# Conditioning slabs in the first feed-forward stage: summed over the contraction by VectorE, turned into columns by products with ones

## The chip, the core and the metric

The kernel runs on one core of one Trainium2 chip. A core has TensorE (PE in the profile; its loading of weights is PEld), VectorE (DVE), ScalarE (ACT), GpSimd (POOL), SyncE (SP, which here only issues transfers) and 16 DMA engines. The metric is the device time of one execution in microseconds (us). Before the change three runs took 2188.81, 2189.91 and 2192.29 us.

## The reference

Two layers over 512 latent and 256 context tokens of 1024 channels, all in 32-bit floats. Each layer is a token mixer (layer 0: a gated linear recurrence in both directions, layer 1: a state-space mixer) and a SwiGLU feed-forward block. A conditioning vector decides six vectors per layer and kind of token (shift, scale and gate, for the mixer and for the feed-forward block):

```python
silu_c = jax.nn.silu(c)
silu_cc = jax.nn.silu(c_ctx)[None]
for i in range(DEPTH):
    mod_l = jnp.split((silu_c @ ada_w[i] + ada_b[i])[:, None], 6, axis=-1)
    mod_c = jnp.split((silu_cc @ ada_w[i] + ada_b[i])[:, None], 6, axis=-1)
    ...
    x_lat = x_lat + g_l * y_lat
    x_lat = x_lat + g2_l * swiglu(rmsnorm(x_lat, norm_w[i, 1]) * (1 + sc2_l) + sh2_l,
                                  ffn_w_in[i], ffn_w_out[i])
```

`ada_w[i]` is 1024 x 6144, so both products with it are a matrix of two rows times a large matrix. The change is about a part of that product for layer 1: 20 of its pieces of 256 columns ("slabs").

## The kernel before, in words

Channels lie on the 128 partitions in 8 blocks, tokens along the free dimension. Every product with a weight matrix goes by panels of 128 output columns. SP loads a panel (`raw`), ACT rounds it (`whi`, line 295), DVE takes the remainder (`wlo`, line 299), and PE multiplies three times per block (line 312): whi with hhi, whi with hlo, wlo with hhi. With 768 tokens these are two halves of 384, so one product of 8 blocks is 48 matmuls. Two buffers hold raw, two whi and wlo, and two slots of PSUM (`G`) the results. All five engines run their own program and meet by semaphores: `pan` counts products that are done, `hi` and `lo` the two parts of the weights, `took0` and `took1` say that a slot has been read. A product needs its `lo` and the slot's `took`; ACT's `whi` for panel n + 2 needs product n done.

The feed-forward stage of layer 0 has two halves of 11 rounds. A round is a gate product and an up product; ACT takes Silu of the gate (`act`), DVE multiplies it by the up product (`mid`), and the pair `mhi` and `mlo` is kept for the products of the way down, 8 in each half. The very first round is peeled for PE: `product_pair` runs gate and up together, 3 blocks apart and half by half, while the normalized tokens (`hhi`, `hlo`) still come tile by tile from ACT and DVE. The last round of each half is peeled too. SP, DVE and ACT have the first round inside their loop.

The slabs for layer 1 are made along the way. In the rounds that carry one (the first, 9 more in the first half, 10 in the second) SP loads 1024 x 256 of `ada_w[1]` into `adaf` (line 408), once the product that last read it is done. Behind the gate product PE multiplies the slab by both conditioning columns (`csil`), in four strips of the array at a time, 16 products (line 421). That leaves rows in a spare part of the gate's slot. ACT copies these to `mrow1` (line 1088). Behind the up product PE turns them into columns with two products with `pick` (line 427), and DVE adds the bias and writes them to `mods` (line 447).

What sets the order around the change is the code's own order on each engine and the semaphores. On SP a round is: panel of gate, panel of up, slab. On DVE a round is: wlo of the next gate panel, wlo of the next up panel, `mods`, `mid`, `mlo`. On PE the entry of the stage is bound to `hlo`, the last of which DVE makes just ahead of its feed-forward loop.

Of the kernel before, what the change touches and what calls it, by code (L numbers as in the profile page):

```python
# [25 lines left out]
P = 128  # L26
# [103 lines left out]
def memory(nc):  # L130

    m, m_at = {}, {}
    base, limit = 16512, 229344

    def run(at, *items):
        for name, shape, *dt in items:
            dt = dt[0] if dt else F32
            n = 2 if dt == BF16 else 4
            for d in shape[1:]:
                n *= d  # L140
            end = at + (n + 31) // 32 * 32
            assert end <= limit, (name, end)
            m_at[name] = at
            m[name] = nc.alloc_sbuf_tensor_at(name, list(shape), dt, offset=at)
            at = end
        return at

    R = run(base,
            ("ident", (P, P)), ("ones", (P, 1)), ("mhalf", (P, 8)), ("carry", (P, 1)), ("csil", (P, KT, 2)), ("pick", (P, 2)),
            ("colA", (P, 97)), ("colB", (P, 96)), ("colC", (P, 120)), ("mods", (P, 2, 48, 2)), ("afac", (P, 2, 2, KT, 2)),  # L150
            ("stat", (P, 8)), ("rstd", (P, 8)), ("lb", (P, 2, HEADS)), ("oml", (P, 2, HEADS)),
            ("segm", (P, T)), ("mask0", (P, NBLK, CH), I32), ("mask1", (P, NBLK, CH), I32),
            *[(f"raw{i}", (P, FH, P)) for i in (0, 1)],
            *[(f"w{w}{i}", (P, FH, P), F32R) for i in (0, 1) for w in ("hi", "lo")],
            ("hhi", (P, KT, T), F32R), ("hlo", (P, KT, T), F32R))
    W = 4 * T
    N = limit - 4 * W
    run(N, *[(f"{n}{i}", (P, T)) for n in ("sq", "hn") for i in (0, 1)])

    assert run(R, ("x0", (P, KT, T)), ("xin", (P, NBLK, D)), ("ada0", (P, KT, 512)), ("ada1", (P, KT, 512)),  # L160
               ("rowA", (97, P)), ("rowB", (96, P)), ("rowC", (120, P)), ("rowD", (48, P)), ("arow0", (P, 512)), ("arow1", (P, 512)),
               ("colD", (P, 2, 3, HEADS)),
               ("lbt", (P, 2, HEADS)), ("lbe", (P, 2, 3, HEADS)),
               ("sqx0", (P, D)), ("sqx1", (P, D)), ("xsum", (P, 8))) <= N
    for w in ("hi", "lo"):
        run(m_at["h" + w], (f"ada{w}", (P, KT, 512)))

    run(R, ("og", (P, HEADS, T)),
        *[(f"{n}{d}", (P, T)) for n in ("kr", "qr", "qe", "kd", "th", "lf", "cum", "gs") for d in (0, 1)],
        *[(n, (P, T)) for n in ("qs", "vT", "osb")], ("osum", (P, 8)),  # L170
        *[(n, (P, NBLK, P)) for n in ("vtm", "kdtm0", "kdtm1")],
        *[(n, (P, NBLK, CH)) for n in ("att0", "att1")], ("attS", (P, NBLK, P)),
        *[(f"sin{d}", (P, NCH, P)) for d in (0, 1)], *[(f"gl{d}", (P, NCH)) for d in (0, 1)],
        ("adaw", (P, KT, SLAB)))
    at_raw = m_at["raw0"] + 4 * KT * P
    run(at_raw, ("mrow0", (P, SLAB)))

    assert run(R, ("mhi", (P, FH, T), F32R), ("x1", (P, KT, T)), ("mlo", (P, FH, T), F32R),
               ("act0", (P, T)), ("mid0", (P, T)), ("mrow1", (P, SLAB)), ("adaf", (P, KT, SLAB))) <= N
    run(m_at["xin"], *[(f"hna{i}", (P, T)) for i in (0, 1)])  # L180
    run(m_at["mlo"], ("sqb0", (P, T)), ("sqb1", (P, T)), ("sumb", (P, T)))

    run(R, *[(n, (2 * NH, NBLK)) for n in ("cl", "dtb", "aneg")], ("dt", (2 * NH, T)), ("cumS", (2 * NH, T)),
        *[(n, (P, NBLK, 2 * NH)) for n in ("shiftT", "wT", "ecT", "dec")],
        ("sel", (P, 2 * HPG), F32R), ("identb", (P, P), BF16), ("neg0", (P, NLAT), BF16), ("neg1", (P, NLAT), BF16), ("dsk", (P, NH // 2)), ("dall", (P, NH)),
        ("z", (P, 2, GT, NLAT)), ("xpad0", (P, T + 8)), ("xpad1", (P, T + 8)), ("acc", (P, T + 2)),
        ("bfm", (P, T)), ("cfm", (P, T)), ("xfm", (P, GT, T)), ("btm", (P, NBLK, P)), ("xtm", (P, NBLK, GW)),
        ("cb", (P, NLAT)), *[(f"e{d}{i}", (P, NLAT)) for d in (0, 1) for i in (0, 1)],
        ("wx0", (P, GW)), ("wx1", (P, GW)), ("st0", (P, GW)), ("st1", (P, GW)),
        ("sc0", (P, GW)), ("sc1", (P, GW)), ("yb", (P, GT, NLAT)), ("ytm", (P, LBLK, GW)),  # L190
        ("cuts", (P, NLAT), F32R))
    run(m_at["yb"], *[(n, (2 * NH, T)) for n in ("dzt", "dza", "dze", "dln", "dt2")])
    run(m_at["yb"], ("yblo", (P, GT, NLAT), F32R))
    run(m_at["ytm"], ("ybhi", (P, GT, NLAT), F32R))
    run(m_at["z"], ("y3hi", (P, GT, NLAT), F32R))
    for w in ("hi", "lo"):
        assert run(m_at["h" + w], ("y" + w, (P, (GROUPS - 1) * GT, NLAT), F32R)) <= m_at["h" + w] + KT * W

    run(m_at["hhi"], ("ofin", (P, LBLK, D)))
    return m  # L200


def program(nc, x, c, ctx_x, c_ctx, ada_w, ada_b, norm_w, ffn_w_in, ffn_w_out, final_norm_w, hg_w_in, hg_lb,
            hg_norm_w, hg_w_out, ssm_w_in, ssm_conv_w, ssm_conv_b, ssm_dt_bias, ssm_a_log, ssm_d, ssm_norm_w,
            ssm_w_out, out):
    with ExitStack() as ctx:
# [7 lines left out]
        x_park0 = nc.dram_tensor("x_park0", (P, KT, T), F32, kind="Internal").ap()  # L214
        y_park = [nc.dram_tensor(f"y_park_{w}", (P, (GROUPS - 1) * GT, NLAT), F32R, kind="Internal").ap() for w in ("hi", "lo")]

        names = """clear rows xin0 xin1 xin2 xin3 xin4 xin5 adain slab0 slab1 slab2 slab3 raw0 raw1 small parked0 back0 back0q mrow parked1 back1 yout yin0 yin1 yin2 outd
            ident cols tpe tdve ada arows modev afac csil lbs hi lo pan took0 took1
            x sq sqd part gat ssum stat rstd rbc hn hhi hlo
            sig lf cum dif ex kd qk vtm kdtm step cp att sf sb osq osr osn turned og0 osp_hi osp_lo  # L220
# [94 lines left out]
                                    stop=(last and k == kt - 1 and i == 2))  # L315
            return ins

        def product_end(pe, tl, ins, rows=None, turn=None, at="adaw", copied=None):
            if rows is not None:
                ins = slab_rows(pe, tl, rows, at)  # L320
            if turn is not None:
                prev = tl + (-1)
                if copied is None:
                    pe.wait_ge(took[prev.slot], prev.turn + 1)
                else:
                    pe.wait_ge(s["mrow"], copied)
                ins = slab_turn(pe, tl, turn)
            ins.then_inc(s["pan"], 1)

        def product(pe, pn, tl, rhi, rlo, kt, segs, k_base=0, first=True, last=True, need=None,  # L330
                    rows=None, turn=None, between=None, at="adaw", copied=None):

            product_begin(pe, pn, tl, first)
            for k in range(kt):
# [2 lines left out]
                ins = product_block(pe, pn, tl, rhi, rlo, k, kt, segs, k_base, first, last)  # L337
                if between is not None:
                    between(k)
            product_end(pe, tl, ins, rows, turn, at, copied)  # L340

        def product_ending(pe, N, pns, tls, rhi, rlo, kt, segs, need, k_base=(0, 0), rows=None, turn=None, used=None):

# [28 lines left out]

        SUMS_AT, SPREAD_AT = 4, 10

        def product_pair(pe, N, pn, tl, segs, rows=None, turn=None, at="adaw"):


            product_begin(pe, pn, tl)
            for e in (0, 1):
                for k in range(KT + LAG):  # L380
# [7 lines left out]
                    if k == KT - 1:  # L388
                        if e:
                            product_end(pe, tl, ins)  # L390
                        elif rows is not None:
                            slab_rows(pe, tl, rows, at)
                    if k == LAG and e == 0:
                        product_begin(pe, pn + 1, tl + 1)
                    if k >= LAG:
                        ins = product_block(pe, pn + 1, tl + 1, m["hhi"], m["hlo"], k - LAG, KT, segs, half=e, apart=False)
            product_end(pe, tl + 1, ins, turn=turn)

        LAG = 3
        STREAM = {1: 3, 2: 4, 3: 2, 4: 4}  # L400
# [28 lines left out]
        def slab_turn(pe, tl, row):  # L429
            for b in (0, 1):  # L430
                ins = turned(pe, spare(tl.slot, 0)[:, 2 * b:2 * b + 2], block(row[:, :], b))
            return ins

        def slab_rows_of(slot):
# [622 lines left out]
        def ffn_tensor(pe, l, segs):  # L1057
            def gate_up(pn, tl, i, cnt, ahead, hf):
                peeled = isinstance(i, int)
                slab = l == 0 and not peeled  # L1060
                product(pe, pn, tl, m["hhi"], m["hlo"], KT, segs,
                        rows=i + (SL_F0 + hf * (FH - 1)) if slab else None, at="adaf")
                product(pe, pn + 1, tl + 1, m["hhi"], m["hlo"], KT, segs,
                        turn=m["mrow1"] if slab else None)

            def begin(pn, tl):
                slab = l == 0
                product_pair(pe, 1 + 2 * l, pn, tl, segs, rows=SL_F0 if slab else None,
                             turn=m["mrow1"] if slab else None, at="adaf")

            def down(pn, tl, j, ahead, hf):
                product(pe, pn, tl, m["mhi"], m["mlo"], FH, segs,
# [8 lines left out]
        def ffn_scalar(act, l, segs):  # L1081
            nt = segs[-1][0] + segs[-1][1]

            def gate_up(pn, tl, i, cnt, ahead, hf):
                split_hi(act, pn + 2, ahead)
                ins = act.activation(as_halves(m["act0"][:, 0:nt], nt), g_tokens(tl.slot, nt), ACT.Silu)
                if l == 0 and not isinstance(i, int):
                    ins = act.activation(in_row(m["mrow1"]), slab_rows_of(tl.slot), ACT.Copy)
                ins.then_inc(took[tl.slot], 1)
                split_hi(act, pn + 3, ahead)  # L1090
                up = tl + 1
# [11 lines left out]
        def ffn_vector(dve, l, segs):  # L1103
            nt = segs[-1][0] + segs[-1][1]

            def gate_up(pn, tl, i, cnt, ahead, hf):
                split_lo(dve, pn + 2, ahead)
                split_lo(dve, pn + 3, ahead)
                up = tl + 1
                dve.wait_ge(took[tl.slot], tl.turn + 1)  # L1110
# [36 lines left out]
        def ffn_sync(sp, l):  # L1147
            w_in, w_out = ffn_w_in[l], ffn_w_out[l]

            def gate_up(pn, tl, i, cnt, ahead, hf):  # L1150
                load_panel(sp, pn, cols_of(w_in, i * P + hf * FH * P), KT)
                load_panel(sp, pn + 1, cols_of(w_in, i * P + (FFN + hf * FH * P)), KT)
                if l == 0 and not isinstance(i, int):
                    slab_load(sp, 1, i * SLAB + (SL_F0 - SL_HGO + hf * (FH - 1)) * SLAB, pn + (-2), to="adaf")

            def down(pn, tl, j, ahead, hf):
                load_panel(sp, pn, cols_of(w_out[hf * FH * P:(hf + 1) * FH * P, :], j * P), FH)
# [919 lines left out]
        def _(dve):  # L2077
# [72 lines left out]
            factors(dve, 0, 1)  # L2150
            ending_dve(dve, 1, SEGS, 0, 2, True, row=m["mrow0"])
            norm_dve(dve, m["x1"], 1, SEGS, 0, 1, lambda v: ended_dve(dve, 1, SEGS, 0, 2, True, v, slab=KT - 2))
            ffn_vector(dve, 0, SEGS)
            l1_vector(dve)

# [68 lines left out]
```

## Time and profile before

| what | us |
|---|---|
| median of three runs | 2189.91 |
| the profiled execution | 2191.29 |
| its span in the trace | 2189.6 |
| PE busy | 2103.0 (96%) |
| PE's weight loads busy | 1877.8 (86%) |
| DVE busy | 1088.5 (50%) |
| ACT busy | 832.1 (38%) |
| strips on `adaf`, PE, 640 passes of 0.272 | 21.1, in part four at a time |

The span is the time from the first to the last instruction that the trace holds; the execution's own time is 1.7 us more. Busy times of engines overlap, so a sum of them says nothing; what counts is the chain of work that ended last. A 32-bit product shows as two passes, each with a weight load and a matmul, and matmuls are pipelined: one that lasts 0.33 us starts 0.17 us after the one ahead of it. The first feed-forward stage runs from about 600 to 1200 us of the span.

### The profile page before, as it was taken

How to read it: one execution, taken by the hardware profiler on the slowest of the kernel's cores; microseconds unless marked ns; L12 is line 12 of the kernel's file. 1: busy time of each engine (PE TensorE's matmuls, PEld its weight loads, DVE VectorE, ACT ScalarE, POOL GpSimd, SP SyncE). 2: the span in 40 equal slices, each digit the busy share in tenths (PEclk: the TensorE clock that was granted, in tenths of full speed). 3: DMA queues.
4: the chain of work that ended last, by engine and by line, in shares of the span. 5: the costliest groups of instructions: out<-in, count | busy, mean ns of one | idle time of the engine just before them, and what ended most of it. 6: DMA issues, size and time to landing. Idle time of an engine off the chain costs nothing.

```text
span 2189.6 us, 33805 instructions
## 1 busy us (share of the span) xinstructions
PE 2103.0 (96%) x13385; PEld 1877.8 (86%) x13400; DVE 1088.5 (50%) x1602; ACT 832.1 (38%) x1283; POOL 49.9 (2%) x78
## 2 busy tenths in 40 slices
PE   6999999998999999999999979999998999999998
PEld 4899999998989999999999867787875787888887
DVE  6655655556452222222223776787777644333334
ACT  3544433343232221122212543848483425522222
POOL 1000000000000000000000100000001000000000
PEclk8999999998999999999999889999999999999999
DMA  7422222223333322233321221121215232332331
GB/s 272 162 80 81 66 88 78 87 68 106 116 98 114 115 87 71 89 115 115 97 71 46 87 67 30 49 86 48 86 48 192 77 96 77 96 113 81 98 109 69
DMA packets 297512, 204.42 MB, mean 93 GB/s; under 512 B 5012, under 2 KB 289037, under 8 KB 295629
## 3 DMA queue, kind: packets, MB, share of 16 engines
q1 hardware_dynamic: 293965, 180.03, 27.1%
q0 software_dynamic: 3456, 23.09, 2.8%
q8 instruction: 68, 1.11, 0.2%
q14 instruction: 23, 0.19, 0.0%
HBM read 189.47 MB, written 13.63 MB: 93 GB/s over the span
## 4 chain that ended last, share of the span: by engine, by line
PE 84%; DVE 6%; ACT 6%; issue 2%; DMA 2%; SPq 0%; ACTq 0%; POOL 0%; DVEq 0%; POOLq 0%
PE G L312 71%; PE G L421 2%; ACT e L1418 1%; PE S L775 1%; PE S L1543 1%; DVE acc L1574 1%; PE S L746 1%; PE S L1539 1%; ACT whi L295 1%; DVE hn L647 1%; DVE hlo L656 1%; DMA adalo<-in_ada_w_dram 1%; DMA ylo<-y_park_lo 1%; DVE wlo L299 1%; PE S L770 1%
## 5 line engine op out<-in xcount | busy, mean ns | idle before, releaser
L312 PE MATMUL G<-hhi,whi 128*128 128x384 f32 (+2 forms) x2336 | 725.9, 369 | 26.1 <-DVE hlo L656 18.0
L312 PE MATMUL G<-hhi,wlo 128*128 128x384 f32 (+2 forms) x2336 | 680.3, 349 | 0.0
L312 PE MATMUL G<-hlo,whi 128*128 128x384 f32 (+2 forms) x2336 | 679.6, 349 | 0.0
L299 DVE TENSOR_TENSOR wlo<-raw,whi 128x1024 fp32r<-128x1024 f32 (+1 forms) x225 | 288.6, 1283 | 767.5 <-ACT whi L295 767.1
L295 ACT ACTIVATE whi<-raw 128x1024 fp32r<-128x1024 f32 (+1 forms) x225 | 249.1, 1107 | 942.1 <-PE G L312 465.5
L312 PEld LDWEIGHTS G<-hhi,whi 128*128 128x128 f32 x2336 | 422.2, 190 | 92.0 <-issue 38.0
L312 PEld LDWEIGHTS G<-hhi,wlo 128*128 128x128 f32 x2336 | 432.0, 190 | 20.3
L312 PEld LDWEIGHTS G<-hlo,whi 128*128 128x128 f32 x2336 | 432.7, 190 | 17.7
L312 PE MATMUL G<-mhi,whi 128*128 128x384 f32 (+2 forms) x550 | 165.6, 346 | 0.0
L312 PE MATMUL G<-mhi,wlo 128*128 128x384 f32 (+2 forms) x550 | 165.2, 345 | 0.0
L312 PE MATMUL G<-mlo,whi 128*128 128x384 f32 (+2 forms) x550 | 165.2, 345 | 0.0
L1574 DVE SCALAR_TENSOR_TENSOR acc<-xpad,colC,acc 128x770 f32<-128x770 f32 (+1 forms) x96 | 93.6, 975 | 33.0 <-ACT acc L1450 25.7
L312 PEld LDWEIGHTS G<-mlo,whi 128*128 128x128 f32 x550 | 101.2, 188 | 6.1
L312 PEld LDWEIGHTS G<-mhi,whi 128*128 128x128 f32 x550 | 101.2, 188 | 6.1
L312 PEld LDWEIGHTS G<-mhi,wlo 128*128 128x128 f32 x550 | 101.1, 188 | 6.0
L627 POOL TENSOR_TENSOR rstd<-stat,mhalf 128x6 f32<-128x6 f32 (+3 forms) x21 | 27.6, 1316 | 2011.2 <-DVE stat L622 2011.2
L1418 ACT ACTIVATE e<-S,shiftT 128x128 f32<-128x128 f32 x256 | 69.8, 394 | 8.2 <-PE S L1729 8.0
L1093 ACT ACTIVATE mhi<-mid 128x768 f32 (+3 forms) x44 | 32.5, 740 | 95.7 <-DVE mid L1113 95.7
L1144 DVE SCALAR_TENSOR_TENSOR x<-G,mods,x 128x384 f32 (+7 forms) x99 | 49.2, 534 | 20.1 <-PE G L312 18.6
L1117 DVE TENSOR_TENSOR mlo<-mid,mhi 128x768 f32 (+3 forms) x44 | 36.3, 825 | 44.2 <-ACT mhi L1093 44.2
L928 DVE SCALAR_TENSOR_TENSOR sin<-sin,gl,S 128x128 f32<-128x128 f32 x160 | 54.9, 348 | 6.7 <-PE S L746 1.6
L580 ACT ACTIVATE hhi<-hn,mods 128x128 fp32r<-128x128 f32 (+2 forms) x64 | 30.2, 504 | 42.9 <-DVE hn L647 42.9
(288 smaller groups left out, 2093.1 us busy)
## 6 DMA issues: line engine op xcount, KB each, us to landing
raw<-in_ffn_w_in_dram SPq DMA_DIRECT2D x88, 512.0 KB, 3.6
raw<-in_ffn_w_out_dram SPq DMA_DIRECT2D x32, 704.0 KB, 4.4
raw<-in_ssm_w_in_dram SPq DMA_DIRECT2D x41, 512.0 KB, 3.6
raw<-in_hg_w_in_dram SPq DMA_DIRECT2D x40, 512.0 KB, 3.7
adaw<-in_ada_w_dram SPq DMA_DIRECT2D x20, 1024.0 KB, 5.3
adaf<-in_ada_w_dram SPq DMA_DIRECT2D x20, 1024.0 KB, 5.0
raw<-in_ssm_w_out_dram SPq DMA_DIRECT2D x16, 512.0 KB, 3.9
ada<-in_ada_w_dram SPq DMA_DIRECT2D x2, 2048.0 KB, 13.1
```

The source lines that it names most:

```text
L295: act.activation(whi[pn.slot][:, 0:kt, :], raw[pn.slot][:, 0:kt, :], ACT.Copy).then_inc(s["hi"], 1)
L299: dve.tensor_tensor(wlo[pn.slot][:, 0:kt, :], raw[pn.slot][:, 0:kt, :], f32(whi[pn.slot][:, 0:kt, :]), ALU.subtract).then_inc(s["lo"], 1)
L312: ins = pe.matmul(G[:, tl.slot, g0:g0 + n], w[pn.slot][:, k, :], r[:, k_base + k, t0:t0 + n], start=(first and k == 0 and i == 0), stop=(l ...
L421: ins = pe.matmul(to[o:o + 2, :], m["csil"][:, k, :], w[:, k, :], start=(k < STRIPS), stop=(k >= KT - STRIPS))
L580: ins = act.activation(m["hhi"][:, k, t0:t0 + n], hn_of(N, v)[:, t0:t0 + n], ACT.Identity, bias=mod(l, 3 * i, k, g))
L627: pool.tensor_tensor(m["rstd"][:, b0:b1], m["stat"][:, b0:b1], m["mhalf"][:, b0:b1], ALU.pow)\
L928: dve.scalar_tensor_tensor(to, sin[d][:, cc, :], gl[d][:, cc:cc + 1], new, ALU.mult, ALU.add).then_inc(own, 1)
L1093: act.activation(m["mhi"][:, bass.ds(i, 1), 0:nt].rearrange("p a t -> p (a t)"), m["mid0"][:, 0:nt], ACT.Copy).then_inc(s["mhi"], 1)
L1117: dve.tensor_tensor(m["mlo"][:, bass.ds(i, 1), 0:nt].rearrange("p a t -> p (a t)"), m["mid0"][:, 0:nt], f32(m["mhi"][:, bass.ds(i, 1), 0:n ...
L1144: ins = dve.scalar_tensor_tensor(xj, G[:, tl.slot, g0:g0 + n], gate, xj, ALU.mult, ALU.add)
L1418: ins = act.activation(block(m[f"e{d}{r}"][:, :], b), block(S[:, d, :], b), ACT.Exp, bias=m["shiftT"][:, b, bass.ds(q * HPG + (d * NH + hh ...
L1574: dve.scalar_tensor_tensor(m["acc"][:, 0:n], xpad[ci % 2][:, k:k + n], m["colC"][:, bass.ds(conv_tile(kind, i, g) + k * CONV_TILES, 1)], m ...
```

## The change

The slab is no longer multiplied by PE. DVE makes, for each of the two conditioning columns, a sum over the 8 blocks of the contraction: block times its factor per partition, added up into `asum0` and `asum1` (128 x 256 each). That is 16 instructions, each with a semaphore `asumd` for the next in the same total. What is left is the sum over partitions: PE multiplies the two totals by a column of ones, for two blocks of 128 columns, four products behind the up product, which give the columns at once. ACT's copy and `mrow1` go. SP loads a slab once the sums of the previous one are done; for the first slab DVE adds one to `asumd` with a small memset (`tick`) behind its normalization. The totals lie where `sq0` lies. The slabs of the other stages keep the old way.

```diff
-               ("act0", (P, T)), ("mid0", (P, T)), ("mrow1", (P, SLAB)), ("adaf", (P, KT, SLAB))) <= N
+               ("act0", (P, T)), ("mid0", (P, T)), ("adaf", (P, KT, SLAB))) <= N
+    run(m_at["sq0"], *[(f"asum{c}", (P, SLAB)) for c in (0, 1)], ("tick", (P, 1)))
 ...
+            if sums is not None:
+                ins = slab_columns_of(pe, tl, sums)
             ins.then_inc(s["pan"], 1)
 ...
+        def slab_sums(dve, a, pn):
+            dve.wait_ge(s["adain"], (a + SL_F0) * 16 + 16)
+            dve.wait_ge(s["pan"], pn.n + 1)
+            for k in range(KT):
+                for c_ in (0, 1):
+                    total, w, f = m[f"asum{c_}"][:, :], m["adaf"][:, k, :], m["csil"][:, k, c_:c_ + 1]
+                    if k == 0:
+                        ins = dve.tensor_scalar(total, w, f, None, ALU.mult)
+                    else:
+                        dve.wait_ge(s["asumd"], a * (2 * KT) + (2 * (k - 1) + c_ + 2))
+                        ins = dve.scalar_tensor_tensor(total, w, f, total, ALU.mult, ALU.add)
+                    ins.then_inc(s["asumd"], 1)
+
+        def slab_columns_of(pe, tl, a):
+            pe.wait_ge(s["asumd"], a * (2 * KT) + (2 * KT + 1))
+            for b in (0, 1):
+                for c_ in (0, 1):
+                    ins = pe.matmul(spare(tl.slot, 0)[:, 2 * b + c_:2 * b + c_ + 1], block(m[f"asum{c_}"][:, :], b),
+                                    ones[:, :], start=True, stop=True)
             return ins
 ...
-                product(pe, pn, tl, m["hhi"], m["hlo"], KT, segs,
-                        rows=i + (SL_F0 + hf * (FH - 1)) if slab else None, at="adaf")
+                product(pe, pn, tl, m["hhi"], m["hlo"], KT, segs)
                 product(pe, pn + 1, tl + 1, m["hhi"], m["hlo"], KT, segs,
-                        turn=m["mrow1"] if slab else None)
+                        sums=i + hf * (FH - 1) if slab else None)
 ...
-                if l == 0 and not isinstance(i, int):
-                    ins = act.activation(in_row(m["mrow1"]), slab_rows_of(tl.slot), ACT.Copy)
                 ins.then_inc(took[tl.slot], 1)
 ...
                 split_lo(dve, pn + 2, ahead)
+                if l == 0 and not isinstance(i, int):
+                    slab_sums(dve, i + hf * (FH - 1), pn)
                 split_lo(dve, pn + 3, ahead)
 ...
                 if l == 0 and not isinstance(i, int):
-                    slab_load(sp, 1, i * SLAB + (SL_F0 - SL_HGO + hf * (FH - 1)) * SLAB, pn + (-2), to="adaf")
+                    a = i + hf * (FH - 1)
+                    sp.wait_ge(s["asumd"], a * (2 * KT) + 1)
+                    slab_load(sp, 1, a * SLAB + (SL_F0 - SL_HGO) * SLAB, pn + (-2), to="adaf")
 ...
             norm_dve(dve, m["x1"], 1, SEGS, 0, 1, lambda v: ended_dve(dve, 1, SEGS, 0, 2, True, v, slab=KT - 2))
+            dve.memset(m["tick"][:, :], 0.0).then_inc(s["asumd"], 1)
             ffn_vector(dve, 0, SEGS)
```

The order of instructions on PE in the loop of the first half, before: the end of the gate product and the slab's strips.

```order
L312 MATMUL G<-hlo,whi_69 128x384 x2
L312 MATMUL G<-hhi,wlo_70 128x384 x2
L411 ISA
L421 MATMUL G<-adaf,csil 2x128 [waits s_adain]
L421 MATMUL G<-adaf,csil 2x128 x15
L303 REGISTER_ALU
L312 MATMUL G<-hhi,whi_71 128x384 [waits s_took1,s_lo]
```

On the same engine now: the end of the up product in that loop and the loop's branch (`ones` and `asum` are the column of ones and the totals).

```order
L313 MATMUL G<-hlo,whi_71 128x384 x2
L313 MATMUL G<-hhi,wlo_72 128x384 x2
L451 ISA
L454 MATMUL G<-ones,asum_129 128x1 [waits s_asumd]
L454 MATMUL G<-ones,asum_130 128x1
L454 MATMUL G<-ones,asum_129 128x1
L454 MATMUL G<-ones,asum_130 128x1
L1068 REGISTER_ALU
L1068 COMPARE_AND_BRANCH
```

The strips are gone behind the gate product, and the four products with ones stand where the two turning products stood.

DVE at the end of the normalization and the start of its feed-forward loop, before.

```order
L656 SCALAR_TENSOR_TENSOR hlo<-hn_78,mods,hhi 128x256
L1044 UNCONDITIONAL_BRANCH
L1044 ISA
L299 TENSOR_TENSOR wlo_70<-raw_67,whi_69 128x1024 [waits s_hi]
L298 REGISTER_ALU
L299 TENSOR_TENSOR wlo_72<-raw_68,whi_71 128x1024 [waits s_hi]
```

DVE at the same place now (the last two rows come six more times in the loop for each total).

```order
L680 SCALAR_TENSOR_TENSOR hlo<-hn_78,mods,hhi 128x256
L2177 MEMSET tick 128x1
L1068 UNCONDITIONAL_BRANCH
L1068 ISA
L300 TENSOR_TENSOR wlo_70<-raw_67,whi_69 128x1024 [waits s_hi]
L438 ISA
L439 REGISTER_ALU [waits s_adain]
L444 TENSOR_SCALAR asum_129<-adaf,csil 128x256 [waits s_pan]
L444 TENSOR_SCALAR asum_130<-adaf,csil 128x256
L446 ISA
L447 SCALAR_TENSOR_TENSOR asum_129<-adaf,csil,asum_129 128x256 [waits s_asumd]
```

The mark stands ahead of the loop, and the 16 sums stand between the two wlo of a round.

SP in the same loop, before: the up panel and the slab.

```order
L289 DMA raw_68<-in_ffn_w_in_dram 128x8x128
L408 ISA [waits s_pan]
L408 DMA adaf<-in_ada_w_dram 128x8x256
L1044 REGISTER_ALU
L1044 COMPARE_AND_BRANCH
```

SP at the same place now.

```order
L290 DMA raw_68<-in_ffn_w_in_dram 128x8x128
L1177 ISA
L409 ISA [waits s_pan,s_asumd]
L409 DMA adaf<-in_ada_w_dram 128x8x256
L1068 REGISTER_ALU
L1068 COMPARE_AND_BRANCH
```

No transfer has moved in SP's order; the slab's load waits for `asumd` as well, and the loads of the next round stand behind it.

## Rows read from the trace of the kernel before

**Rows 1.** The page's part on the chain that ended last, by engine.

```profile
PE 84%; DVE 6%; ACT 6%; issue 2%; DMA 2%; SPq 0%; ACTq 0%; POOL 0%; DVEq 0%; POOLq 0%
```

**Rows 2.** The chain in order of time: start us, us, what.

```profile
652.10 8.52 PE G L312 x48
660.97 8.43 PE G L312 x48
670.38 8.53 PE G L312 x48
...
807.21 116.59 PE G L312 x672
```

**Rows 3.** Timeline of PE at 606 us: start, us, engine, line, operation.

```profile
606.38 0.77 PE L592 MATMUL S<-ones,sumb 128*128 128x1 f32 x6
607.01 0.42 PE L312 MATMUL G<-hhi,whi 128*128 128x384 f32 x1
607.27 0.34 PE L312 MATMUL G<-hlo,whi 128*128 128x384 f32 x1
```

**Rows 4.** Timeline, three places: DVE; ACT and DVE; PE and ACT.

```profile
662.10 1.22 DVE L299 TENSOR_TENSOR wlo<-raw,whi 128x1024 fp32r<-128x1024 f32 x1 [7.61 <-ACT whi L295]
663.24 0.15 DVE L447 TENSOR_TENSOR mods<-G,colB 128x4 f32 x1
...
780.13 1.06 ACT L295 ACTIVATE whi<-raw 128x1024 fp32r<-128x1024 f32 x1 [5.23 <-PE G L421]
...
781.22 1.23 DVE L299 TENSOR_TENSOR wlo<-raw,whi 128x1024 fp32r<-128x1024 f32 x1 [5.20 <-ACT whi L295]
...
815.47 0.51 PE L312 MATMUL G<-hhi,whi 128*128 128x384 f32 x2
815.73 1.38 ACT L295 ACTIVATE whi<-raw 128x1408 fp32r<-128x1408 f32 x1 [4.27 <-PE G L312]
```

**Rows 5.** Groups of DVE by form (busy, mean ns), then its timeline at two places.

```profile
L1144 DVE SCALAR_TENSOR_TENSOR x<-G,mods,x 128x384 f32 x18 | 11.0, 611 | 0.0
L1144 DVE SCALAR_TENSOR_TENSOR x<-G,mods,x 128x256 f32 x18 | 8.5, 475 | 0.0
L983 DVE TENSOR_SCALAR lf<-th 128x768 f32<-128x768 f32 x16 | 8.2, 553 | 0.0
...
559.74 1.26 DVE L1144 SCALAR_TENSOR_TENSOR x<-G,mods,x 128x384 f32 x3
...
1398.44 1.02 DVE L1574 SCALAR_TENSOR_TENSOR acc<-xpad,colC,acc 128x770 f32<-128x770 f32 x1 [1.83 <-ACT acc L1450]
1399.61 3.35 DVE L1574 SCALAR_TENSOR_TENSOR acc<-xpad,colC,acc 128x770 f32<-128x770 f32 x3 [0.15 <-DVE acc L1574]
```

**Rows 6.** Timeline of the stage's entry, then issues: count, KB, median us to landing.

```profile
611.93 6.76 SPq L289 DMA_DIRECT2D raw<-in_ffn_w_in_dram  x2
...
638.29 0.75 DVE L656 SCALAR_TENSOR_TENSOR hlo<-hn,mods,hhi 128x128 fp32r<-128x128 f32 x2 [0.21 <-ACT hhi L580]
...
640.00 1.06 ACT L295 ACTIVATE whi<-raw 128x1024 fp32r<-128x1024 f32 x1 [1.74 <-PE G L312]
...
642.08 0.61 PE L427 MATMUL G<-pick,mrow 128*128 128x2 f32 x4
...
642.55 0.59 PE L312 MATMUL G<-hhi,whi 128*128 128x384 f32 x2
...
raw<-in_ffn_w_in_dram SPq DMA_DIRECT2D x88, 512.0 KB, 3.6
...
adaf<-in_ada_w_dram SPq DMA_DIRECT2D x20, 1024.0 KB, 5.0
```

**Rows 7.** Windows: us, busy of PE, PEld, DVE, ACT, POOL, then PE's clock, DMA.

```profile
517.00:524.00 7.00, 1.94 (x13) 1.67 (x14) 6.47 (x19) 4.68 (x7) 0.00 (x0) 0.64 0.59 213
524.00:532.00 8.00, 8.00 (x42) 5.56 (x43) 6.77 (x11) 0.00 (x0) 0.00 (x0) 0.50 0.00 0
...
621.00:625.00 4.00, 4.00 (x18) 4.00 (x17) 2.98 (x6) 1.23 (x2) 0.85 (x1) 0.57 0.07 21
```

More of the change, by code:

```diff
@@ L215, in program @@
         y_park = [nc.dram_tensor(f"y_park_{w}", (P, (GROUPS - 1) * GT, NLAT), F32R, kind="Internal").ap() for w in ("hi", "lo")]
-        names = """clear rows xin0 xin1 xin2 xin3 xin4 xin5 adain slab0 slab1 slab2 slab3 raw0 raw1 small parked0 back0 back0q mrow parked1 back1 yout yin0 yin1 yin2 outd
+        names = """clear rows xin0 xin1 xin2 xin3 xin4 xin5 adain slab0 slab1 slab2 slab3 raw0 raw1 small parked0 back0 back0q mrow asum asumd parked1 back1 yout yin0 yin1 yin2 outd
             ident cols tpe tdve ada arows modev afac csil lbs hi lo pan took0 took1
@@ L316, in product_block, with product_end @@
             return ins
-        def product_end(pe, tl, ins, rows=None, turn=None, at="adaw", copied=None):
+        def product_end(pe, tl, ins, rows=None, turn=None, at="adaw", copied=None, sums=None):
             if rows is not None:
@@ L327, in product_end @@
                 ins = slab_turn(pe, tl, turn)
+            if sums is not None:
+                ins = slab_columns_of(pe, tl, sums)
             ins.then_inc(s["pan"], 1)
         def product(pe, pn, tl, rhi, rlo, kt, segs, k_base=0, first=True, last=True, need=None,
-                    rows=None, turn=None, between=None, at="adaw", copied=None):
+                    rows=None, turn=None, between=None, at="adaw", copied=None, sums=None):
             product_begin(pe, pn, tl, first)
@@ L339, in product @@
                     between(k)
-            product_end(pe, tl, ins, rows, turn, at, copied)
+            product_end(pe, tl, ins, rows, turn, at, copied, sums)
         def product_ending(pe, N, pns, tls, rhi, rlo, kt, segs, need, k_base=(0, 0), rows=None, turn=None, used=None):
@@ L373, in program, with product_pair @@
         SUMS_AT, SPREAD_AT = 4, 10
-        def product_pair(pe, N, pn, tl, segs, rows=None, turn=None, at="adaw"):
+        def product_pair(pe, N, pn, tl, segs, sums=None):
             product_begin(pe, pn, tl)
@@ L390, in product_pair @@
                             product_end(pe, tl, ins)
-                        elif rows is not None:
-                            slab_rows(pe, tl, rows, at)
                     if k == LAG and e == 0:
@@ L396, in product_pair @@
                         ins = product_block(pe, pn + 1, tl + 1, m["hhi"], m["hlo"], k - LAG, KT, segs, half=e, apart=False)
-            product_end(pe, tl + 1, ins, turn=turn)
+            product_end(pe, tl + 1, ins, sums=sums)
         LAG = 3
@@ L431, in slab_turn @@
                 ins = turned(pe, spare(tl.slot, 0)[:, 2 * b:2 * b + 2], block(row[:, :], b))
+            return ins
+        def slab_sums(dve, a, pn):
[16 more added lines that the diff above has]
+                                    ones[:, :], start=True, stop=True)
             return ins
@@ L1060, in gate_up @@
                 slab = l == 0 and not peeled
-                product(pe, pn, tl, m["hhi"], m["hlo"], KT, segs,
-                        rows=i + (SL_F0 + hf * (FH - 1)) if slab else None, at="adaf")
+                product(pe, pn, tl, m["hhi"], m["hlo"], KT, segs)
                 product(pe, pn + 1, tl + 1, m["hhi"], m["hlo"], KT, segs,
-                        turn=m["mrow1"] if slab else None)
+                        sums=i + hf * (FH - 1) if slab else None)
             def begin(pn, tl):
                 slab = l == 0
-                product_pair(pe, 1 + 2 * l, pn, tl, segs, rows=SL_F0 if slab else None,
-                             turn=m["mrow1"] if slab else None, at="adaf")
+                product_pair(pe, 1 + 2 * l, pn, tl, segs, sums=0 if slab else None)
             def down(pn, tl, j, ahead, hf):
```

## The prediction

> **What bounds the kernel now.** I read the chain of waits first: TensorE (PE) holds 84% of the time that ends last, VectorE (DVE) 6% and ScalarE (ACT) 6% [rows 1]. Then I followed the same chain through the first feed-forward stage, where it is all PE. One round of the stage's loop is a gate product and an up product of 48 matmuls each. The reader should see that up products start at 652.10 and 670.38 and a gate product at 660.97, so a round takes 18.28 us, while 672 matmuls with nothing between them take 116.59 us, 8.33 us for 48 [rows 2]. Two bare products are 16.66 us; the remaining 1.62 us are the two places at which the slab's own matmuls stand: 660.97 - 652.10 - 8.33 = 0.54 us behind the up product (the two that turn the rows), and 1.08 us behind the gate product (16 products with the slab's strips). So PE's work there is on the path in full, and any of it that goes is time gained. Last I looked at what DVE and ACT do in a round and when, since the change puts a wait of PE on DVE, and at the entry into the stage, where the path is not PE alone.
>
> **What goes from PE.** 20 slabs are made in this stage: one in the peeled pair of products that opens it, 9 in the loop of the first half, 10 in the loop of the second. In the 19 loop rounds 1.62 us go. In the opening pair nothing goes with the strips: they stand where PE then waits for the last tiles of hlo, so PE only waits longer. ACT's copy of the rows (20 times) goes too, at no price either way: ACT has waited for PE.
>
> **What comes to PE.** Four products with the column of ones behind each up product. The nearest row is the sum over squares, three products with the same ones: they fill 606.38 to 607.01, and the matmul behind them is 0.26 us ahead of its follower where 0.17 is usual [rows 3]. They show as six passes, so 0.105 us a pass, and the four new ones are eight: 0.84 + 0.09 = 0.93 us. From the turn's four passes, 0.54 us, one gets 0.54 + 4 x 0.105 = 0.96. Behind a wait they start with an empty pipeline: in the opening pair, at the end of waits, the turn's four passes took 642.55 - 642.08 = 0.47 us, 0.05 over four of 0.105 [rows 6]. I take 1.03 us where PE has waited.
>
> **Does PE wait for the sums?** This is the term that decides the loop. All times are from F, the start of the up product. The gate product's end releases ACT's whi at F + 0.26 (815.47 to 815.73), wlo follows 1.09 later (780.13 to 781.22), and DVE's next instruction 1.14 later (662.10 to 663.24) [rows 4]: the sums begin at F + 2.49. They are 16 instructions of 128x256. The three gated additions are pieces of 384, 128 and 256 columns; together they take 1.26 us, the last lasts 0.475, so the third starts 0.785 after the first. That is two steps, of 384 and 128 columns; their mean, 0.39, is the step of 256, though one lasts 0.475 [rows 5]: they overlap. 13 steps of 0.39 and the last's 0.475 make 5.55. The two that only multiply are cheaper: 768 columns in 0.553 us; I take 0.25 us each (bounds: 0.2, and 0.39 as for the others). In all 6.05 us, so the sums end at F + 8.54 and PE can start on them at F + 8.6. PE is there at F + 8.33. It waits about 0.3 us, and the place costs 0.3 + 1.03 = 1.33 us instead of 1.62. Gain 0.29 x 19 = 5.5 us. The two totals take turns, so each instruction waits for the one before the last, which has ended long before; only if each waited for its own predecessor would the step be that of the convolution, (3.35 - 1.02) / 2 = 1.165 for 1.02 us of work, 0.145 on top: 0.62 here [rows 5]. Bounds of the loop: no wait at all gives 0.69 x 19 = 13.1 us gained, steps of 0.42 and dear multiplications nothing gained.
>
> The rule of the Trainium skill that speaks against the change is in "VectorE: DVE Perf Modes", section "The DRAIN you can't avoid": the next vector instruction starts only once the pipe is empty. By it each step would be the whole 0.475. The section "Two Vector instructions with no wait between them" limits it to held ones and lets others start earlier, with which the 1.26 us of the three additions [rows 5] agree.
>
> Behind the waiting PE stand the loop's branch and the next gate product; behind the sums on DVE stand wlo of the next up panel, the columns' copy and the gate-times-up product, none of which is due before F + 8.33 + 8.33. SP now waits for the previous sums before it loads a slab, and the next panel's load is queued behind that: issued near F + 8.8 instead of F + 2.4, due at F + 18.3. 5.0 + 1.4 us of transfer fit, with some 3 us to spare.
>
> **The entry into the stage.** The wait that the first slab's load gets is for a first mark that DVE gives behind its last hlo: 638.29 + 0.75 = 639.04, the mark at about 639.05 [rows 6]. Before, the slab was in place long before its products, and the panels F0+2 and F0+3 (the stage's third and fourth) were issued at 611.93 and 6.4 us later [rows 6]. Now SP stands at the slab until 639.05; the slab's load goes out near 639.25 and panel F0+2 half a us later. The slab takes 5.0 us to land, half as many bytes take 3.6, so 0.5 MB more are 1.4 us [rows 6]: the panel is there at 639.25 + 5.0 + 1.4 = 645.65, where whi stood at 640.00 in the trace. whi 645.7, wlo 646.8, sums 647.9 to 654.0, PE 654.1, columns done and next product at 655.1 instead of 642.55: 12.5 us lost. If the panel's load were not held up by the slab's, it would land at 643.3 and the loss be 10.2; if the third load shared the engines too, 13.9.
>
> A page that bears on this is "DMA: Bandwidth & Descriptors", section "Queues, rings and completion order": each DMA engine takes its ring's descriptors in order. By it the panel comes last and the 12.5 stand; by the panel's own median landing it would be 10.2. No row here shows two such loads issued together.
>
> Then the clock. PE will have been idle for 12 us. In the trace, after a stretch in which it was busy for 1.94 of 7 us, it stood at a granted clock of 0.50 (1.2 GHz) for 8 us of full work, 4 us lost; after the shorter waits ahead of 621 us it had 0.57 for 4 us, 1.7 lost [rows 7]. I take 4, the nearer row. Entry: 12.5 + 4 = 16.5 us, between 11.9 and 18.
>
> **Sum.** 16.5 - 5.5 = 11 us slower. Against the profiled execution's 2191.3 us (span 2189.6 and 1.7 around it) this is 2202.3; that run is 1.4 above the median of the three, 2189.9, so the median to expect is 2201.
>
> **Rivals.**
> - The sums step by whole durations or more. Steps of 0.475 make them 7.4 us, a place 2.65, 19 x 1.0 = 20 us lost in the loop and 1.3 more at the entry: 38 us, 2228. Steps of 0.62 make about 54 lost in the loop: some 2262. For it: every sum carries a wait with a value from a register. Against it: the wait is for the one before the last, and register work stands between the three additions too.
> - Not slower. One mechanism at one place: the sums are done before PE has finished the up product, so the loop gives its full 13.1 us, against 12 to 16.5 at the entry: 2188.7 to 2193. It decides when the 16 instructions take less than 5.8 us, against my 6.05. For it: only 0.25 us are between. Against it: even then the entry eats it, and a gain of over 0.2% (about what a measurement of this kernel tells from no change) needs an entry near 9 us.
> - The entry costs only the sums: slab and panel are there in time, sums from 642.2 to 648.3, 7 us and little of the clock. Net +2: 2192. Against it: SP's rows in the change, where the slab's load names the sums' semaphore ahead of the panel.
>
> **How the numbers follow.** Forecast 0.72, sums in whole steps 0.10, not slower 0.14, cheap entry 0.04. The likeliest case's own range is 2193 to 2208 (loop gain 0 to 9.5, entry 12 to 17.5). To hold 8 in 10 over all cases: 2191 to 2212. Slower by over 0.2% takes nearly all of the first two cases, less 0.04 for their low edge: 0.78; within 0.2% is most of the other two and that edge: 0.18; faster 0.04.
>
> **What would show it.** Rounds of 18.0 us instead of 18.28 in the chain; a short wait of the ones' products for the sums each round, 0.2 to 0.5 us; sums of 6 us; a first slab load at 639, PE idle from 642 to 654, then some us at a granted clock of 0.50. The forecast is wrong if the loop's waits are over 1 us or none, or if PE is idle at the entry for much less than 10 us.

## The result and the profile after

| what | before | after |
|---|---|---|
| median, us | 2190.69 (6 runs) | 2198.44 (6 runs) |
| profiled execution, us | 2191.29 | 2203.58 |
| its span, us | 2189.6 | 2201.9 |
| PE busy, us | 2103.0 | 2098.1 |
| DVE busy, us | 1088.5 | 1210.1 |
| ACT busy, us | 832.1 | 828.0 |

The change makes the kernel slower: ratio 1.0039, 95% interval 1.0028 to 1.0050, which is 6 to 11 us, or some 0.4%. PE has 5 us less to do, the aim is reached, and the time is still longer. The profiled execution is a long one of its kind, 5.1 us over its median. 5.03 us of its delay are there before the changed stage begins (the last hlo, the low part of the last normalized tile, starts at 643.32 instead of 638.29), in a part that the change does not touch. So in both traces the stage is measured below from that hlo on, not from the start of the span.

The page's chain by engine after the change, which answers to [rows 1]:

```profile
PE 76%; DVE 10%; ACT 7%; issue 6%; DMA 1%; SPq 0%; ACTq 0%; DVEq 0%
```

8 points have gone from PE to others. What PE waited for between 600 and 1120 us (us in total, times, longest):

```profile
PE G L454 <- DVE asum L447: 15.4, 20, 12.4
```

All 20 products with ones wait for the sums, one of them 12.4 us, the 19 others 3.0 us together. The long one is at the entry; the timeline there answers to [rows 6] (start, length, engine, line, operation, idle before and releaser):

```profile
643.32 0.75 DVE L680 SCALAR_TENSOR_TENSOR hlo<-hn,mods,hhi 128x128 fp32r<-128x128 f32 x2 [0.21 <-ACT hhi L604]
644.02 0.06 DVE L2177 MEMSET tick<- 128x1 f32 x1
644.27 0.37 SPq L409 DMA_DIRECT2D adaf<-in_ada_w_dram  x1
645.18 1.69 SPq L290 DMA_DIRECT2D raw<-in_ffn_w_in_dram  x2
651.01 1.06 ACT L296 ACTIVATE whi<-raw 128x1024 fp32r<-128x1024 f32 x1 [7.72 <-DMA raw<-in_ffn_w_in_dram]
...
652.10 1.23 DVE L300 TENSOR_TENSOR wlo<-raw,whi 128x1024 fp32r<-128x1024 f32 x1 [8.02 <-ACT whi L296]
653.25 0.61 DVE L444 TENSOR_SCALAR asum<-adaf,csil 128x256 f32<-128x256 f32 x2
...
659.45 1.87 PE L454 MATMUL G<-ones,asum 128*128 128x1 f32 x8 [12.36 <-DVE asum L447]
...
661.18 0.99 PE L313 MATMUL G<-hhi,whi 128*128 128x384 f32 x2
```

The reader sees one chain from top to bottom: mark, slab's load, panel's load behind it, whi, wlo, sums, products with ones. Before, the next product started 4.26 us behind the start of the last hlo (642.55 - 638.29); now it is 17.86 us. The clock there (windows: us, busy of PE, PEld, DVE, ACT, POOL, PE's clock, DMA), which answers to [rows 7]:

```profile
646.00:652.00 6.00, 1.08 (x7) 0.76 (x5) 0.00 (x0) 0.99 (x2) 0.00 (x0) 0.86 1.03 329
652.00:656.00 4.00, 0.00 (x0) 0.00 (x0) 3.90 (x9) 0.77 (x2) 0.00 (x0) 0.50 0.00 0
656.00:660.00 4.00, 0.55 (x3) 0.55 (x3) 3.40 (x9) 0.00 (x0) 0.00 (x0) 0.50 0.00 0
660.00:664.00 4.00, 4.00 (x16) 4.00 (x16) 1.55 (x3) 1.06 (x1) 0.00 (x0) 0.50 0.80 256
664.00:668.00 4.00, 4.00 (x16) 4.00 (x15) 1.56 (x2) 0.84 (x1) 0.00 (x0) 0.58 0.89 268
```

It fell to 1.2 GHz while PE was idle and stayed there into the next product. The chain in order of time, which answers to [rows 2]:

```profile
661.32 11.31 PE G L313 x48
...
682.15 8.47 PE G L313 x48
...
700.14 8.46 PE G L313 x48
```

The product behind the wait takes 11.31 us instead of 8.43, 2.9 lost. Then the rounds are 700.14 - 682.15 = 17.99 us instead of 18.28. One of them in the timeline, which answers to [rows 4]:

```profile
672.65 1.06 ACT L296 ACTIVATE whi<-raw 128x1024 fp32r<-128x1024 f32 x1 [7.07 <-PE G L313]
...
674.89 0.61 DVE L444 TENSOR_SCALAR asum<-adaf,csil 128x256 f32<-128x256 f32 x2
675.41 5.63 DVE L447 SCALAR_TENSOR_TENSOR asum<-adaf,csil,asum 128x256 f32<-128x256 f32 x14
...
680.43 0.51 PE L313 MATMUL G<-hhi,wlo 128*128 128x384 f32 x2
681.10 1.05 PE L454 MATMUL G<-ones,asum 128*128 128x1 f32 x8 [0.16 <-DVE asum L447]
682.01 0.60 PE L313 MATMUL G<-hhi,whi 128*128 128x384 f32 x2
```

The 16 sums take 681.04 - 674.89 = 6.15 us. The 14 longer ones step by (5.63 - 0.48) / 13 = 0.40 us though each lasts 0.48. PE waits 0.16 us for them; the profile counts this from the end of the last matmul of the up product. Matmuls overlap, so the products with ones could have started earlier than that end; e_six below shows by how much.

### The profile page after: what moved, and what is told of

The parts are those of the page before. It is cut to its first block, busy times and chain, and to the rows that moved or that the text cites. A ratio compares the mean times of both kernels' runs of the same rounds, so it can differ in the third digit from the quotient of the medians.

```text
span 2201.9 us, 33327 instructions
## 1 busy us (share of the span) xinstructions
PE 2098.1 (95%) x12825; PEld 1875.0 (85%) x12840; DVE 1210.1 (55%) x1923; ACT 828.0 (38%) x1263; POOL 51.1 (2%) x78
## 4 chain that ended last, share of the span: by engine, by line
PE 76%; DVE 10%; ACT 7%; issue 6%; DMA 1%; SPq 0%; ACTq 0%; DVEq 0%
PE G L313 62%; DVE asum L447 2%; ACT whi L296 2%; ACT e L1442 1%; PE S L799 1%; PE S L1567 1%; DVE acc L1598 1%; PE S L770 1%; PE G L454 1%; PE S L1563 1%; PE G L422 1%; DVE hn L671 1%; DVE hlo L680 1%; DMA adalo<-in_ada_w_dram 1%; DVE wlo L300 1%
## 5 line engine op out<-in xcount | busy, mean ns | idle before, releaser
L447 DVE SCALAR_TENSOR_TENSOR asum<-adaf,csil,asum 128x256 f32<-128x256 f32 x280 | 112.5, 480 | 0.0
```

What stands on the lines that cost most here:

```text
L447: ins = dve.scalar_tensor_tensor(total, w, f, total, ALU.mult, ALU.add)
```

## The experiments

Medians and intervals are those of runs beside the kernel before on the same chip. The theory is that of the prediction: the entry loses 15 us or so because the first slab's load now waits for the end of the normalization, and the loop gains 0.3 us a round because cheaper products come with a short wait. The rivals are B, the sums cost in the loop too, or the loss at the entry is not from the loads, and C, the new way brings a gain elsewhere that the two terms do not hold. The sizes of the two terms were open too, since the first trace's 10.6 to 11.2 us are more than the 7.8 between the medians.

**c_again: the changed kernel once more.** No edit.

> The changed kernel once more, for a second trace and more runs. In the first trace the entry into the stage cost 16.7 us (PE idle 12.4 us, then slow) and each of 19 rounds was 0.29 us shorter, 11.2 us in all, while the medians are only 7.8 apart. Theory A: both terms come again within 1 us (PE idle at the entry 12 to 13 us, rounds of 17.99 us), and what lacks to 7.8 lies outside the stage, where PE's granted clock falls at another moment. Rival: the entry varies, and this trace shows PE idle there for well under 10 us, with rounds as before.

2199.42 us, ratio 1.0041 (1.0028 to 1.0055). PE's wait at the entry was 12.3 us and the later rounds were again 17.96 to 18.00, so the two places and their waits come again. The whole cost of the entry did not come within the 1 us that theory A allowed. What varied is the clock: in this trace (chain of waits) the product behind the wait took

```profile
656.21 9.77 PE G L313 x48
```

instead of 11.31 us. To sum up the stage I measure from the start of the last hlo to the sum of squares in the next normalization, six passes with ones, in each trace. This timeline row ends the stage before the change (1196.91 - 638.29 = 558.6 us):

```profile
1196.91 0.77 PE L592 MATMUL S<-ones,hn 128*128 128x1 f32 x6
```

and this one after it (1212.54 - 643.32 = 569.2):

```profile
1212.54 0.77 PE L616 MATMUL S<-ones,hn 128*128 128x1 f32 x6
```

In c_again it is 567.5. The stage is longer by 10.6 us in one trace and 8.9 in the other. From there to ACT's first `xpad` in layer 1 it took 43.8 us before, 40.5 in the first trace after and 43.7 in c_again. In the 40.5 the granted clock fell once, in the two others twice, with stretches of 4 us at 0.50, in that second normalization, which has short waits in both kernels. So part of what the medians lack to the stage's loss can be the clock elsewhere. The traces of the other kernels here have 40.5 to 44.0 us for that stretch (e_serial 42.4) without an order that I can name, so this is seen but not proven to be the whole of it.

**e_tick: the first slab's load early.** The mark is given ahead of the normalization.

```diff
+            dve.memset(m["tick"][:, :], 0.0).then_inc(s["asumd"], 1)
             factors(dve, 0, 1)
             ending_dve(dve, 1, SEGS, 0, 2, True, row=m["mrow0"])
             norm_dve(...)
-            dve.memset(m["tick"][:, :], 0.0).then_inc(s["asumd"], 1)
```

> DVE's mark for the first slab's load stands ahead of the normalization instead of behind it, so the first slab and the panels behind it are loaded some 30 us earlier. Theory A (the late load holds the panel, the panel holds whi, wlo and the sums): PE's wait at the entry falls from 12.4 to about 6.1 us (whi at the gate's end, sums from 2.5 us behind it, 6 us long, PE there 2.1 us behind the gate), the slow clock behind it costs 0 to 3 us, the loop is as in the changed kernel; 2190 to 2194 us, 6 to 9 us below the changed kernel. Rival B (the loads are hidden, the loss is in the sums and the products with ones): no change against the changed kernel, 2198.

2192.63 us, 1.0006 (0.9997 to 1.0015) of before, about 6 us under the changed kernel. In its timeline whi no longer waits for a transfer, and PE's wait is halved:

```profile
640.99 1.06 ACT L296 ACTIVATE whi<-raw 128x1024 fp32r<-128x1024 f32 x1 [1.77 <-PE G L313]
...
649.43 1.86 PE L454 MATMUL G<-ones,asum 128*128 128x1 f32 x8 [6.40 <-DVE asum L447]
```

Theory A's 6.1 us are 6.4. Rival B falls. That the loads cost 6 of the 12.4 us is shown; the other 6.4 are the sums: they start at 643.23, 0.2 us behind the end of the peeled up product at 643.04, and take 6.15 us.

**e_oldfirst: the first slab the old way, 19 the new way.** The first round is peeled for all engines.

```diff
-                product_pair(pe, 1 + 2 * l, pn, tl, segs, sums=0 if slab else None)
+                product_pair(pe, 1 + 2 * l, pn, tl, segs, rows=SL_F0 if slab else None,
+                             turn=m["mrow1"] if slab else None, at="adaf")
...
+                if l == 0 and hf == 0 and isinstance(i, int) and i == 0:
+                    ins = act.activation(in_row(m["mrow1"]), slab_rows_of(tl.slot), ACT.Copy)
```

> The first slab goes the old way (strips, copy by ACT, turn), the other 19 by the new one. Theory A: the entry's loss is gone and the 19 rounds keep 0.29 us each: 5.5 us below before, 2185, PE idle at the entry for under 1 us. Rival B: the sums cost in the loop too, and it is not under before. Rival C (what is missing from 11 us is a real gain elsewhere in the changed kernel that comes with the new way): 8 to 9 us below before.

2184.86 us, 0.9969 (0.9958 to 0.9979): 5.8 us under before, expected were 5.5. The products with ones (timeline, two rounds) stand 17.98 us apart:

```profile
663.29 1.05 PE L456 MATMUL G<-ones,asum 128*128 128x1 f32 x8 [0.16 <-DVE asum L449]
...
681.27 1.05 PE L456 MATMUL G<-ones,asum 128*128 128x1 f32 x8 [0.16 <-DVE asum L449]
```

The stage took 1194.71 - 641.89 = 552.8 us, 5.8 less than before. The loop's term is measured and rival B falls: the new way pays in the loop. Rival C's 8 to 9 us are not excluded by the times of this run alone, whose interval is 4.6 to 9.2 us; the next run decides on it.

**e_newfirst: the other half alone.** The first slab the new way, 19 the old way.

```diff
-                if l == 0 and not isinstance(i, int):
-                    slab_sums(dve, i + hf * (FH - 1), pn)
+                if l == 0 and hf == 0 and isinstance(i, int) and i == 0:
+                    slab_sums(dve, 0, pn)
...
+                        rows=i + (SL_F0 + hf * (FH - 1)) if slab else None, at="adaf")
```

> Only the first slab goes the new way, the other 19 the old one. Theory A: the whole entry loss and no gain: 15 to 17 us above before, 2205 to 2208, PE idle at the entry about 12 us, rounds of 18.28 us. Rival C: 12 to 14 us above, as the medians of the changed kernel have it (7.8 + 5.5).

2208.49 us, 1.0082 (1.0068 to 1.0095): 17.8 us over before, between 15 and 21. PE's wait was 12.0 us:

```profile
655.90 1.87 PE L454 MATMUL G<-ones,asum 128*128 128x1 f32 x8 [11.97 <-DVE asum L447]
```

The stage took 14.6 us longer (1213.37 - 640.17 = 573.2), the rounds were 18.28. Theory A has the place and the bulk; 17.8 is above its 15 to 17, which the interval still reaches. Rival C's 12 to 14 us lie below the interval, so C falls. The two halves by medians add up to 17.8 - 5.8 = 12.0 against 7.8 to 8.7 for the whole, by stages to 14.6 - 5.8 = 8.8 against 8.9 and 10.6. The stages add up within the clock's play; for the medians the intervals allow it, and no more can be said.

**e_six: fewer sums.** The sums go over 6 of the 8 blocks; two blocks' part of each slab is left out, so its columns are not the true ones.

```diff
-            for k in range(KT):
+            for k in range(KT - 2):
```

> The sums go over 6 of the 8 blocks only (two blocks' part of the slab is left out), 12 instructions instead of 16, the rest as in the changed kernel. Theory: in the loop PE waits 0.16 us a round for the sums, and four steps of 0.40 us end them 1.6 us sooner, so the wait goes and no more: rounds of 17.7 to 17.85 us instead of 17.98, 2.5 to 5 us in 19 rounds; at the entry the full 1.6 us are saved. 4 to 7 us below the changed kernel. Rival (the sums are not what PE waits for in the loop): rounds stay 17.98, 1.6 us saved at the entry only.

2191.47 us, 1.0000 (0.9988 to 1.0013), 7 us under the changed kernel. In the loop no wait of PE for the sums is left, and the products with ones (timeline, two rounds) stand

```profile
674.94 0.51 PE L313 MATMUL G<-hhi,wlo 128*128 128x384 f32 x2
675.28 0.95 PE L454 MATMUL G<-ones,asum 128*128 128x1 f32 x8
676.09 0.60 PE L313 MATMUL G<-hhi,whi 128*128 128x384 f32 x2
...
692.85 0.95 PE L454 MATMUL G<-ones,asum 128*128 128x1 f32 x8
```

17.57 us apart, a little under the 17.7 that I expected at best. So what shows as a wait of 0.16 us costs 0.41 a round. The rows say where: from the up product's last two matmuls to the products with ones it was 681.10 - 680.43 = 0.67 us in the changed kernel and is 675.28 - 674.94 = 0.34 here, 0.3 less; and the products with ones hold PE for 676.09 - 675.28 = 0.81 us instead of 682.01 - 681.10 = 0.91. The place costs 17.57 - 16.66 = 0.91 us without a wait, 17.98 - 16.66 = 1.32 with one.

**e_serial: every sum waits for its predecessor.**

```diff
-                        dve.wait_ge(s["asumd"], a * (2 * KT) + (2 * (k - 1) + c_ + 2))
+                        dve.wait_ge(s["asumd"], a * (2 * KT) + (2 * (k - 1) + c_ + 3))
```

> Each sum waits for its own predecessor instead of the one before the last. By the convolution's step (0.145 us on top of the duration) the steps are 0.62 us: the 14 sums take 3 us more, PE's wait grows by that in each round: rounds of 20.9 us, 19 x 2.9 = 55 us and 3 at the entry, 58 us above the changed kernel. By 0.035 us on top, as in the convolution outside a loop, steps are 0.51 us: 1.6 us a round, 32 us in all.

2269.43 us (two runs), 1.0354 (1.0333 to 1.0374), 70 us above the changed kernel, more than either size that I gave. The steps were the smaller of the two that I named. DVE's timeline has

```profile
694.42 7.26 DVE L447 SCALAR_TENSOR_TENSOR asum<-adaf,csil,asum 128x256 f32<-128x256 f32 x14
```

(7.26 - 0.485) / 13 = 0.52 us, duration plus 0.035. So the 0.145 of the convolution in [rows 5] is not the price of a wait on the predecessor in these sums. But PE's wait of 1.9 us in each round brings something that I had not priced:

```profile
721.46 1.37 PE L454 MATMUL G<-ones,asum 128*128 128x1 f32 x8 [1.91 <-DVE asum L447]
722.68 0.99 PE L313 MATMUL G<-hhi,whi 128*128 128x384 f32 x2
```

and in the chain the product behind it

```profile
722.82 11.28 PE G L313 x48
```

takes 11.28 us; its neighbours behind the same wait 8.45, 9.8 and 10.0. The granted clock fell (it was 0.69 from 722 to 733 us), though PE was idle for only 1.9 us in each round of 20. A round at full clock was 701.73 to 721.46, 19.73 us, as 1.9 us of waiting make it; others were 21 to 23. Over the stage the clock was 0.93. The longer waits are 19 x 1.75 us in the loop and 1.7 at the entry, 35 us; what is left of the 70 I put down to the clock.

**e_best and e_ahead: the sums where DVE is idle.** A version that should beat both kernels. The sums do not need the gate product to be done. They need their slab, and the last round's products with ones must have read the totals; so they go ahead of the gate's wlo. e_best is this on e_oldfirst, e_ahead on e_tick.

```diff
-            dve.wait_ge(s["pan"], pn.n + 1)
+            dve.wait_ge(s["pan"], pn.n)
...
-                split_lo(dve, pn + 2, ahead)
                 if l == 0 and not isinstance(i, int):
                     slab_sums(dve, i + hf * (FH - 1), pn)
+                split_lo(dve, pn + 2, ahead)
```

> The first slab goes the old way and in the loop the 16 sums stand ahead of the gate's wlo, where DVE is idle, so they start some 4 us sooner. Theory: PE's wait for them is gone, as with 12 sums in place of 16, and nothing else is late: rounds of 17.57 us instead of 18.28, 19 x 0.71 = 13.5 us below before, 2177. Rival (wlo, now behind the sums, comes late, or the sums' own inputs do): rounds of 17.98 or more, 2185 or above.

2175.56 us, 0.9934 (0.9920 to 0.9949): 15.2 us faster than before, 23 faster than the change as made. Its timeline has the sums ahead of wlo and the products with ones with no wait, 17.57 us apart (676.96 and 694.53):

```profile
684.35 5.63 DVE L449 SCALAR_TENSOR_TENSOR asum<-adaf,csil,asum 128x256 f32<-128x256 f32 x14
686.40 1.07 ACT L296 ACTIVATE whi<-raw 128x1024 fp32r<-128x1024 f32 x1 [4.23 <-PE G L313]
...
689.89 1.22 DVE L300 TENSOR_TENSOR wlo<-raw,whi 128x1024 fp32r<-128x1024 f32 x1
...
694.53 0.95 PE L456 MATMUL G<-ones,asum 128*128 128x1 f32 x8
```

wlo starts 3.5 us behind whi instead of 1.1, and PE does not wait for it. The stage is 545.2 us (1183.48 - 638.29), 13.4 less than before, where 13.5 were worked out.

> All 20 slabs by the new way, the mark for the first load ahead of the normalization, the sums ahead of the gate's wlo. At the entry the sums start behind the last hlo (639.1) and end 6.1 us later, 3.1 us behind PE's need, and the products with ones add 0.5: 3.6 us lost if the clock stays at 2.4 GHz, 5 to 6 if it falls. Loop as above, 13.5 us gained: 8 to 10 us below before, 2181 to 2183. Rival (the entry is bound by more than slab and sums): PE idle there for 6 us as with the early mark alone.

2185.44 us, 0.9980 (0.9968 to 0.9992): 5.4 us faster than before, less than the 8 to 10 expected. The wait at the entry is the 3.1 us that was worked out:

```profile
646.41 1.78 PE L454 MATMUL G<-ones,asum 128*128 128x1 f32 x8 [3.11 <-DVE asum L447]
648.05 0.99 PE L313 MATMUL G<-hhi,whi 128*128 128x384 f32 x2
```

Behind even that one the granted clock fell to 0.50 (windows, as above):

```profile
648.00:652.00 4.00, 4.00 (x13) 4.00 (x14) 2.16 (x3) 1.45 (x2) 0.00 (x0) 0.50 1.00 319
```

Its stage was 1191.33 - 639.54 = 551.8 us, 6.8 less than before, so against e_best the entry cost 13.4 - 6.8 = 6.6 us for 3.1 of idle time. The rest is the lower clock, and the products with ones, which take 648.05 - 646.41 = 1.64 us. The rival falls.

## Why the prediction was right, and where a term was off

The forecast was 2201 us, 11 slower; measured are 2198.4 and 7.8 slower (by the ratio 8.5). Direction and both places are as forecast, and the time is within the range. By stages it was 10.6 us in the first trace and 8.9 in the second.

- **Rounds.** 18.28 to 17.99 us, forecast 0.29 less: as worked out. e_oldfirst has 5.8 us for 19 of them where 5.5 stood.
- **The products with ones.** Forecast 0.93 us without a wait, with wait and restart 1.33; measured 0.91 and 1.32. The forecast counts the wait from the time at which the next matmul could start, not from the end of the last one, so its 0.3 is not to be held against the profile's 0.16. Counted as it counts, the wait is the 0.3 us later start that e_six shows, and the restart is 0.91 - 0.81 = 0.10, as put. But the 0.1 had no full working: the row that it leans on gave 0.05 for half as many passes.
- **The sums.** Steps of 0.39 and 0.25, 6.05 us in all; measured 0.40, 0.26 and 6.15. They step by 0.40 us though each lasts 0.48. The rule of the Trainium skill that the next instruction starts once the pipe is empty ("VectorE: DVE Perf Modes", section "The DRAIN you can't avoid") does not fit these steps. By the same page of the Trainium skill, section "Two Vector instructions with no wait between them", an instruction that is not held starts earlier, and the trace agrees.
- **The low bound of the loop** was added up wrongly. Steps of 0.42 with multiplications of 0.39 give 13 x 0.42 + 0.475 + 2 x 0.39 = 6.7 us of sums and a place of 1.97 us, which is 6.5 us lost in the loop and not "nothing gained". What was measured lies far from it, so the forecast did not suffer.
- **Steps with a wait on the predecessor.** Put at 0.62 after the convolution; e_serial shows 0.52, so the rival's price was too high. This term belongs to a rival and did not enter the sum.
- **The entry's chain.** Every link came: mark, slab, panel, whi, wlo, sums. From the last hlo's start the panel landed after 7.7 us (651.01 - 643.32), forecast 7.4; the wait was 12.4 us, forecast 12.1. The panel behind the slab's load was there 5.8 us after its issue (645.18 to 651.01), where 3.6 was the median before. By the Trainium skill ("DMA: Bandwidth & Descriptors", section "Queues, rings and completion order") each DMA engine takes the descriptors of a ring in order, so the panel's stand behind the slab's; the trace agrees.
- **The step that was mis-sized: the clock.** Behind the entry's wait 4 us were put, from the stretch that had 8 us at 1.2 GHz. The slow product lost 2.9 us in one trace and 1.35 in two others (c_again, e_newfirst), and the products with ones took 0.8 us longer than in the loop: 2.2 to 3.7 in all. The entry's term was put at 16.5 us. It is 17.86 - 4.26 + 2.9 = 16.5 in the first trace and by stages 14.6 in e_newfirst, so that it met the first trace to a tenth is luck.
- **Not priced at all:** what the changed timing does to the clock at later places. The next normalization took 43.8, 40.5, 43.7 us in three traces. It can be that the medians' 7.8 us, against 8.9 and 10.6 by stages, have this cause; no run here isolates it.

The rivals: held sums did not come. The cheap entry, slab and panel in time, did not come either; e_tick, which loads them early, is that case, and PE still waited 6.4 us there. The case "not slower" had its point at 5.8 us of sums and 6.15 were measured; by its own working even shorter sums would about have balanced the entry. e_six, with the sums made short, is what that looks like: level with before.

## What to carry to other kernels

When work goes from the bound engine to an idle one, the gain is decided by when the idle engine can start, not by how much room it has: here 16 instructions in a DVE half idle made the bound engine lose 0.41 us a round in one place of its order and nothing in another, one statement earlier. A new wait in a loop has its worst case in the first round, where there is no earlier round to hide it; look there at what else stands in the same queue, since a load that waits holds all loads behind it. And a wait of the bound engine costs its length, a restart, and often some us of slow clock.

## What the runs showed of the hardware

- What the profile shows as a wait of 0.16 us of PE, ahead of a short group of products, cost 0.41 us: rounds of 17.98 and 17.57 us. The group started 0.3 us later than without the wait and took 0.91 us instead of 0.81.
- PE idle for 3.1 us once (e_ahead) was followed by a granted clock of 0.50 and cost 6.6 us in all. Idle for 1.9 us in each round of 20 (e_serial), the clock fell behind some of the waits and not behind others; products of 8.4 us took up to 11.3. Idle for 0.16 us in each round of 18 (the changed kernel), it had a granted clock of 1.00 from 676 to 1112 us.
- DVE instructions of 128x256 that last 0.48 us stepped by 0.40 us where each waited for the one before the last, and by 0.52 where each waited for its predecessor (e_serial). For 14 of them that is 5.63 against 7.26 us. Two totals that take turns make the first kind of wait enough; a single total was not run.
